# Issuing each segment's output projection one segment later in a hybrid mixer layer on eight cores

## The diff under test

The output projection becomes a function of the segment. After the last pair's branches of segment 1 it is issued for segment 0, after those of segment 2 for segment 1, and then for segment 2. Every chunk of it now counts down the distance to the ones matmuls; before, only the other groups did.

```diff
+                def output_projection(s):
+                    lo, hi = parts[s]
+                    for js in WO_GROUPS:
+                        for j in js:
+                            b, was = take(("po",) + g + (j, s), ("resm",) + g + (j, s))
+                            p.wait_ge(*was)
+                            for k in WO_EARLY:
...
+                                mm(PS[:, b, 0:hi - lo], slot(l, run, i)[:, q * 128:(q + 1) * 128], mbf[:, k, lo:hi], k == WO_EARLY[0], False, hi - lo)
+                        for j in js:
+                            b = log.bank[("po",) + g + (j, s)]
+                            for k in WO_LATE:
...
+                                p.wait_ge("mbf", l, run, k, s)
+                                ins = mm(PS[:, b, 0:hi - lo], slot(l, run, i)[:, q * 128:(q + 1) * 128], mbf[:, k, lo:hi], False, k == WO_LATE[-1], hi - lo)
+                            end(ins, "po", l, run, j, s)
+                            group_done()
+                    ones_next.append([norm_number("m", l, run, s), ONES_MIX])
...
-                    for s, (lo, hi) in enumerate(parts):
+                    for s in range(3):
                         for jj in range(2):
                             for br in range(3):
                                 branch(jp, jj, br, s)
-                        for js in WO_GROUPS:
...
-                        ones_next.append([norm_number("m", l, run, s), ONES_MIX])
+                        if s > 0:
+                            output_projection(s - 1)
+                    output_projection(2)
```

More of the change, by code:

```diff
@@ L637, in branch @@
                         proj(l, run, "py", key, ("gy",) + key, "w_b_out", j, preB, lo, hi, lambda k: p.wait_ge("preB", l, run, 7, 2))
+                def output_projection(s):
[5 more added lines that the diff above has]
+                            for k in WO_EARLY:
+                                i, q = WHERE["w_o", k, j]
+                                p.wait_ge("w%d" % PLACE[l, run, i], l, run, i)
+                                p.wait_ge("mbf", l, run, k, s)
[3 more added lines that the diff above has]
+                            for k in WO_LATE:
+                                i, q = WHERE["w_o", k, j]
+                                p.wait_ge("w%d" % PLACE[l, run, i], l, run, i)
+                                p.wait_ge("mbf", l, run, k, s)
+                                ins = mm(PS[:, b, 0:hi - lo], slot(l, run, i)[:, q * 128:(q + 1) * 128], mbf[:, k, lo:hi], False, k == WO_LATE[-1], hi - lo)
+                            end(ins, "po", l, run, j, s)
+                            group_done()
+                    ones_next.append([norm_number("m", l, run, s), ONES_MIX])
                 if run == 0:
```

## The computation

```python
for l in range(DEPTH):                      # 2 layers, D_MODEL = 1024
    h = x * (1.0 + sc1) + sh1
    z = h @ w_in[l] + b_in[l]
    ...
    g_a, g_b, g_c = jnp.split(jax.nn.sigmoid(zg), 3, axis=-1)
    merged = g_a * y_a + g_b * y_b + g_c * y_c
    x = layer_norm(ALPHA * x + gt1 * (merged @ w_o[l]), ln1_g[l], ln1_b[l])

    h = x * (1.0 + sc2) + sh2
    up_a, up_g = jnp.split(h @ w_up[l] + b_up[l], 2, axis=-1)
    f = jax.nn.gelu(causal_dwconv(up_a, conv_ffn[l]) + conv_ffn_b[l]) * up_g
    x = layer_norm(ALPHA * x + gt2 * (f @ w_down[l]), ln2_g[l], ln2_b[l])
```

## Baseline

| what | value |
|---|---|
| time, median of 3 executions | 2448.36 us (2447.64 to 2448.51) |
| span of the profiled execution, slowest core | 2445.0 us |
| span of the eight cores | 2440.1 to 2445.0 us |
| TensorE (PE) busy | 2358.0 us, 96% |
| VectorE (DVE) busy | 1826.2 us, 75% |
| ScalarE (ACT) busy | 1340.6 us, 55% |
| first tail, 390 to 405 us: PE, DVE, ACT busy of 15 us | 13.72, 14.72, 10.26 |
| chain that ended last: PE | 85% |
| mean granted TensorE clock, core 3 | 0.996 |

### Profiler output for the unedited kernel

One profiled execution on the slowest core, in us unless ns is written; L12 is line 12 of the kernel. 1 busy time (PEld: TensorE's weight loads), 2 busy tenths in 40 slices (PEclk: granted clock), 3 DMA queues, 4 the chain that ended last, 5 costly groups with the idle time before them and its releaser, 6 DMA issues.

```text
span 2445.0 us, 49380 instructions; the slowest of 8 cores (2440.1 to 2445.0 us)
## 1 busy us (share of the span) xinstructions
PE 2358.0 (96%) x15840; PEld 1529.8 (63%) x15840; DVE 1826.2 (75%) x3634; ACT 1340.6 (55%) x2495; POOL 190.6 (8%) x357
## 2 busy tenths in 40 slices
PE   2899999999999999999999999999999999999997
PEld 1556666666666666666665666666666566666664
DVE  4687779887887787987678755887667875588756
ACT  4334656895533565797443334588533334468844
POOL 0110000000001000010001001000000100100000
PEclk9999999999999999999999999999999999999998
DMA  8837884574636784575494535345316253644413
GB/s 241 153 62 141 197 189 78 112 166 88 112 53 122 167 206 94 87 147 112 91 176 101 105 70 96 63 75 89 70 20 111 39 101 71 112 70 79 78 18 71
DMA packets 79724, 258.69 MB, mean 106 GB/s; under 512 B 9072, under 2 KB 21360, under 8 KB 79472
## 3 DMA queue, kind: packets, MB, share of 16 engines
q0 software_dynamic: 45792, 166.22, 41.4%
q1 hardware_dynamic: 33680, 89.31, 11.7%
HBM read 409.05 MB, written 12.65 MB: 172 GB/s over the span
## 4 chain that ended last, share of the span: by engine, by line
PE 85%; DVE 4%; ACT 4%; issue 3%; DMA 2%; SPq 1%; DVEq 0%; ACTq 0%; POOL 0%; POOLq 0%
PE PS L509 85%; DMA xT<-xs 2%; ACT segs L769 2%; DVE segs L1020 1%; ACT L769 1%; SPq L1560 1%; DVE big L1020 1%; DVE xT L1017 0%; DVE xT L1020 0%; ACT hT L769 0%; ACT lns L769 0%; DMA wsl<-wstream 0%; DVE rows L1017 0%; DVEq L294 0%; DVE lns L1017 0%
## 5 line engine op out<-in xcount | busy, mean ns | idle before, releaser
L509 PE MATMUL PS<-hT,wsl 128*128 128x362 bf16 (+9 forms) x9312 | 1451.9, 311 | 56.6 <-ACT hT L769 44.2
L509 PEld LDWEIGHTS PS<-hT,wsl 128*128 128x128 bf16 x9312 | 903.4, 98 | 528.6 <-issue 66.8
L509 PE MATMUL PS<-big,wsl 128*128 128x298 bf16 (+6 forms) x3264 | 519.4, 311 | 0.0
L509 PEld LDWEIGHTS PS<-big,wsl 128*128 128x128 bf16 x3264 | 318.5, 98 | 162.9
L1020 DVE SCALAR_TENSOR_TENSOR segs<-segs,vecs_s 128x362 f32<-128x362 f32 (+5 forms) x528 | 305.3, 578 | 43.0 <-ACT segs L769 8.2
L769 ACT ACTIVATE segs<-PS,vecs_s 128x364 f32<-128x364 f32 (+14 forms) x456 | 247.5, 543 | 132.9 <-PE PS L509 96.5
L769 ACT ACTIVATE segs<-segs,vecs_s 128x298 f32<-128x298 f32 (+5 forms) x528 | 295.2, 580 | 43.1 <-DVE segs L1020 19.0
L1020 DVE SCALAR_TENSOR_TENSOR big<-PS,vecs_s,segs 128x362 bf16<-128x362 f32 (+13 forms) x444 | 252.4, 576 | 88.1 <-PE PS L509 62.5
L769 ACT ACTIVATE segs<-PS,hb 128x362 f32<-128x362 f32 (+6 forms) x288 | 155.7, 550 | 235.1 <-PE PS L509 203.5
L1489 POOL DMA_DIRECT2D wsl<-wstream x266 | 143.2, 539 | 1740.1 <-PE PS L509 1584.6
L1020 DVE SCALAR_TENSOR_TENSOR segs<-segs,PS 128x362 f32<-128x362 f32 (+6 forms) x192 | 97.7, 514 | 138.2 <-PE PS L509 103.0
(11 more groups left out here) (102 smaller groups left out, 1728.4 us busy)
## 6 DMA issues: line engine op xcount, KB each, us to landing
wsl<-wstream POOLq DMA_DIRECT2D x266, 512.0 KB, 8.5
rows<-wada SPq DMA_DIRECT2D x83, 512.0 KB, 6.6
rows<-wstream POOLq DMA_DIRECT2D x46, 512.0 KB, 7.9
big<-wada SPq DMA_DIRECT2D x13, 512.0 KB, 13.7
rows<-xs SPq DMA_DIRECT2D x8, 576.0 KB, 4.5
folded<-wsl SPq DMA_DIRECT2D x8, 512.0 KB, 10.9
wsl<-folded SPq DMA_DIRECT2D x8, 512.0 KB, 3.4
xT<-xs SPq DMA_DIRECT2D x2, 1448.0 KB, 33.7
```

The source lines that it names most:

```text
L509: return p.e.matmul(out, lhsT, rhs, start=start, stop=stop)
```

## Timing with the edit

The kernel now needs 1.1% more time.

The changed kernel takes 2475.14 us (median) against 2448.36 us before: 26.8 us more, a ratio of 1.011 with a 95% interval of 1.0098 to 1.0122. It is slower, and the time lies above the predicted range. The cores of the profiled execution have spans of 2465.3 to 2473.4 us, so no single core makes the difference. In some executions one die shows a lower granted clock and takes longer; all times, ratios and rows here leave such dies out.

The account below looks back on a forecast made before the run. The prediction took TensorE to bound the kernel where the change acts, stopping only for VectorE's results. Its terms summed as 2448.4 - 11 + 12 + 2 = about 2451 us, with a range from 2438 to 2463 us.

Parts of the forecast that it names:

- That the waits for the merged channels go: In the tails, late projection matmuls wait for merged channels; with branches between projection and inputs, about 11 us should go.
- That the ones matmuls wait instead: In each of the four tails, segment 2's ones matmuls were to wait 2 to 4 us, adding about 12 us.
- 0 to 1 us per tail further on: Next stage after each tail: it starts with two norms' backlog on VectorE and ScalarE; 2 us in the sum.
- the norm of segment 1 keeps its distance: In the tail, five groups still lie before segment 1's ones matmuls, so their waits stay near 1 to 2 us.
- That TensorE bounds the tail: Where the change acts, TensorE is busy nearly all the time and stops only for VectorE's results.

## Afterwards

### Why the prediction was wrong

The prediction was 2451 us, with a range of 2438 to 2463 us; measured are 2475.14 us against 2448.36 us before.

**That the waits for the merged channels go.** Right in kind. About 11 us of TensorE's waits were to be removed, out of 12.6 us in ten waits. Only eight of these waits, 10.5 us, were for merged channels, and all of them went. The other two, 2.2 us, stand at ones matmuls near the end of the kernel, and stayed.

**That the ones matmuls wait instead.** Near in sum, wrong in its parts. The prediction left the waits of segment 1 as they were and gave those of segment 2 about 3 us in each of the four tails, 12 us. Segment 1 waited 5.3 us instead of 2.7, and segment 2 waited 0.95, 0.71, 3.26 and 2.73 us, 7.7 in all: together 10.2 us more, partly by luck. The costs behind the estimate were also taken from rows of other instructions (876 ns for two channels is the norm's subtraction or multiplication). The running additions at 346 columns last 0.51 us each and begin 0.43 us apart, close to the 0.44 us assumed, so this did no harm. The norm's four multiplications, as long as the four subtractions that were counted as 3.5 us, were left out.

**"0 to 1 us per tail further on".** This is the step that failed. The four feed-forward stages became 34.6 us longer, 7.2, 6.8, 10.1 and 10.6 us. Of this, 7.7 us are the waits of the ones matmuls of segment 2, which stand five groups into that stage; the other 27 us came where the prediction had put 2. The tails themselves became 6.3 us shorter. The prediction had said that the norm of segment 1 keeps its distance, because five groups still lie ahead of its ones matmuls. That looked at the wrong end of the norm. What shrank is the distance from the ones matmuls to the use of the result, since the branches of segment 2 no longer lie between. The last channel of segment 1 was scaled at 418.08 us before, about 2 us after the start of the feed-forward stage, and at 438.09 us after, 23 us after that start, where TensorE had stopped for it for 2.66 us. Putting the ones matmuls of this segment another three chunks later cost about 10 us more (2487.71 us).

**That TensorE bounds the tail.** This is why the term was put so low. The prediction took TensorE's waits away on one side and added waits on the other. But around the feed-forward stage's start VectorE and ScalarE, which make what TensorE reads next, have almost no room. The main cause of the measured outcome is that TensorE enters the feed-forward stage with more of their work still open, because the projections of segments 1 and 2 stand right ahead of it, and stops there until it is done. In the first pass, counted over the same instructions of TensorE in both kernels (the last 66 us or so), VectorE had done 48.15 us of work by then instead of 53.25 us, and the stage lost 7.2 us; in the other passes VectorE was 5.6, 7.6 and 6.6 us behind. Where the projections of segments 0 and 1 both stood ahead of the last branches, VectorE was 1.97 us ahead at that point and the feed-forward stages lost nothing (4.0 us shorter over the four passes). That kernel took 2477.13 us all the same, since VectorE then fell behind inside the tail: waits of 7.08, 5.70, 6.55 and 7.18 us for the merged channels of segment 2 came in place of the stops.

About half of the loss hangs on one part of the change, projection 0 being issued one segment later. In the 30 us in which TensorE then ran branches only, VectorE had 15.36 us of work instead of 21.41, and the tails gained little. With projection 0 back in its place VectorE had 21.40 us there, the tails became 15.4 us shorter instead of 6.3, and the kernel was 13 us slower than before instead of 27. The feed-forward stages still lost 30.5 us: in the first pass VectorE was 5.47 us behind at their start, as much as with the whole change, but TensorE stood there 4 us sooner. How much work VectorE has counts too: with 12 of its additions per segment cut to one column in both orders, they differed by 11.9 us instead of 26.8. The early shortage alone does not give the size of the loss: it is 6.0 to 6.7 us in every pass, where the passes lost 5.9, 5.9, 8.0 and 8.6 us.

**What was not foreseen: the clock.** TensorE's busy time grew by 13.6 us, as the granted clock fell to half behind several of the new waits, and the growth of waits and of busy time, 13.8 and 13.6 us, adds up to all but 1 us of the loss. Read so, the clock looks like half of the cause. It isn't. With the pauses filled by matmuls without use, the kernel's own matmuls took about 13 us less and the time stayed (2477.98 us, ratio 1.0109 against 1.011); the matmuls behind the last scaled channel of segment 1 began 50.11 us after the ones matmuls of segment 0 in both. Slow matmuls filled time that would have been a wait.

What stays open is which of the two engines sets the moment at which TensorE can go on: VectorE by its rate, or ScalarE by its fixed order. ScalarE was busy 12.11 of the 13.2 us ahead of the stop of 2.66 us (425.00 to 438.20 us), VectorE 11.19. With the additions cut, and with projection 0 in its place, the same stop of 2.66 us is there, which points to the fixed order of the norm's steps among those of the feed-forward stage. No run changed that order alone, and none put the ones matmuls of segment 1 earlier.

### What to carry to other kernels

Before an order of issue is changed to remove waits of the busiest engine, look at the engines that take its results, stage by stage: VectorE was busy 75% of the span, but 88% of the 36 us ahead of the first feed-forward stage, and 94% of the same stretch after the change. A producer that is put off by one block starves the consumer in front and overloads it behind, and the loss turns up wherever the program next waits. So compare in both traces the work that the consumer has done when the producer reaches the same instruction, rather than the list of waits or the same time on the clock. And count a norm's distance to the use of its result as well as to its inputs.

### What the runs showed of the hardware

Waits of 2 to 3 us were followed by a lower granted clock in some places (0.66 as the mean of 5 us behind a wait of 2.16 us and behind one of 2.66 us), while the kernel before, with its longest stop in a tail at 1.95 us, shows 1.00 in all its stretches of 10 us there. The length of the wait alone does not decide it. Behind the longest such wait of the changed kernel, 3.26 us in the third pass, the clock stayed at 1.00, and so it did behind one of 2.66 us (at 432.13 us) in the changed kernel with the additions cut, here in this order (stretch; its length and PE, PEld, DVE, ACT and POOL busy in us; granted clock, DMA share, GB/s):

```profile
1613.90:1618.90 5.00, 4.80 (x31) 3.01 (x32) 4.70 (x9) 2.81 (x6) 0.00 (x0) 1.00 0.18 36
432.00:437.00 5.00, 4.87 (x32) 3.16 (x33) 3.93 (x8) 4.79 (x8) 0.00 (x0) 1.00 0.00 0
```

Where speed was lost, it cost no time, as another engine set the pace (2477.98 us with the pauses filled, 2475.14 us without). So "waits plus longer matmuls" balances the account without naming the cause.

A load of ScalarE's tables between two steps took 1.28 us, and the next step began 1.29 us after the load did (427.43 and 428.72 us, in the first pass of the changed kernel). The Trainium skill, page "ScalarE: Activation LUTs", section "What ACT_TABLE_LOAD costs", gives about 1283 ns for the load, which the trace has to the hundredth, and about 1380 ns of draining beside it, 2.66 us in all; here the step before ended at 427.41 us and the next one began at 428.72, 1.31 us apart, so the trace shows no such drain.
